# Three mLSTM heads written out instead of looped, and ScalarE's output copy moved ahead of the exponentials in its slot

**Trace summary.** How to read it: one execution, slowest core, us unless ns; L and a number is a source line. 1 busy time by engine, 2 the same in 40 slices (tenths; PEclk the granted TensorE clock), 3 DMA queues, 4 the chain that set the end, 5 groups by cost and what they waited for, 6 DMA issues and landing times.

```text
span 1749.4 us, 23113 instructions
## 1 busy us (share of the span) xinstructions
PE 1729.9 (99%) x7964; PEld 1432.8 (82%) x7964; DVE 1373.0 (78%) x1753; ACT 964.7 (55%) x1344; POOL 20.0 (1%) x33
## 2 busy tenths in 40 slices
PE   9999999999999999999999999999999999999997
PEld 7888888888888888888888788878888888888886
DVE  7557786687967777778887788778878988888876
ACT  7535554455556566655555455545555565564553
POOL 0000000000000000000000000000000000000000
PEclk9999999999999999999999999999999999999999
DMA  9757666565664444456656565656565656666675
GB/s 385 239 178 235 215 195 206 194 200 193 214 209 143 156 151 142 142 170 216 209 185 214 189 216 173 217 185 221 180 215 207 216 185 211 217 221 211 217 262 183
DMA packets 98348, 354.93 MB, mean 203 GB/s; under 512 B 10688, under 2 KB 11200, under 8 KB 97472
## 3 DMA queue, kind: packets, MB, share of 16 engines
q1 hardware_dynamic: 94480, 336.96, 57.3%
q10 hardware_dynamic: 3760, 16.52, 2.7%
HBM read 347.67 MB, written 5.77 MB: 202 GB/s over the span
## 4 chain that ended last, share of the span: by engine, by line
PE 97%; DVE 1%; ACT 1%; issue 0%; DMA 0%; SPq 0%; DVEq 0%; POOLq 0%; POOL 0%; ACTq 0%
PE acc_a L772 12%; PE acc_a L774 12%; PE acc_a L773 12%; PE acc_b L772 11%; PE acc_b L774 11%; PE acc_b L773 11%; PE bank_xy L772 4%; PE bank_xy L774 4%; PE bank_xy L773 4%; PE bank_z L772 2%; PE bank_z L773 2%; PE bank_z L774 2%; PE bank_v L772 2%; PE bank_v L774 2%; PE bank_v L773 2%; PE bank_z L1119 1%
## 5 line engine op out<-in xcount | busy, mean ns | idle before, releaser
L1831 DVE TENSOR_TENSOR w_split<-w_raw,w_split 128x1024 fp32r<-128x1024 f32 x471 | 572.5, 1228 | 210.1 <-ACT w_split L1306 200.1
L1306 ACT ACTIVATE w_split<-w_raw 128x1024 fp32r<-128x1024 f32 x470 | 492.8, 1056 | 323.2 <-PE acc_b L774 148.5
L772 PE MATMUL acc_a<-w_split,lhs_hi 128*128 128x512 f32 x892 | 351.0, 393 | 0.2 <-DVE w_split L1831 0.2
L774 PE MATMUL acc_a<-w_split,lhs_lo 128*128 128x512 f32 x892 | 348.0, 390 | 0.0
L773 PE MATMUL acc_a<-w_split,lhs_hi 128*128 128x512 f32 x892 | 347.7, 390 | 0.0
L772 PE MATMUL acc_b<-w_split,lhs_hi 128*128 128x512 f32 x814 | 320.2, 393 | 0.0
L774 PE MATMUL acc_b<-w_split,lhs_lo 128*128 128x512 f32 x814 | 317.2, 390 | 0.0
L773 PE MATMUL acc_b<-w_split,lhs_hi 128*128 128x512 f32 x814 | 316.9, 389 | 0.0
L774 PEld LDWEIGHTS acc_a<-w_split,lhs_lo 128*128 128x128 f32 x892 | 167.4, 188 | 35.9 <-issue 0.2
L772 PEld LDWEIGHTS acc_a<-w_split,lhs_hi 128*128 128x128 f32 x892 | 167.5, 188 | 33.2 <-issue 1.3
L773 PEld LDWEIGHTS acc_a<-w_split,lhs_hi 128*128 128x128 f32 x892 | 167.6, 188 | 30.9
(11 more groups left out here) (513 smaller groups left out, 2375.7 us busy)
## 6 DMA issues: line engine op xcount, KB each, us to landing
w_raw<-in_w_all SPq DMA_DIRECT2D x614, 512.0 KB
m_s_lo<-s_lo_kept ACTq DMA_DIRECT2D x4, 1536.0 KB, 8.1
wide<-in_x SPq DMA_DIRECT2D x8, 512.0 KB, 10.6
xres<-in_x ACTq DMA_DIRECT2D x8, 512.0 KB, 5.4
out_y<-wide SPq DMA_DIRECT2D x8, 512.0 KB, 3.6
gained_x<-in_x_cols_first SPq DMA_DIRECT2D x6, 512.0 KB, 8.2
toe<-in_toe_bias ACTq DMA_DIRECT2D x4, 512.0 KB, 6.0
gain_f<-in_final_norm_gain ACTq DMA_DIRECT2D x1, 2048.0 KB, 10.2
```

The lines of the kernel that those rows point to most:

```text
L772: pe.matmul(dst, a[0], b[0], start=start, stop=False)
L774: return pe.matmul(dst, a[1], b[0], start=False, stop=stop)
L1306: act.activation(w_hi[:, cols], w_raw[:, cols], ACT.Copy).then_inc(hi_done, 1)
L1831: dve.tensor_tensor(w_lo[:, cols], w_raw[:, cols], w_hi[:, cols].bitcast(F32), ALU.subtract).then_inc(lo_done, 1)
```

**Old kernel.**

| what | value |
|---|---|
| median of 3 runs | 1749.76 us (1749.44 to 1752.56) |
| profiled execution | 1751.2 us |
| its span | 1749.4 us |
| mean granted TensorE clock | 0.996 |
| TensorE busy | 1729.9 us (99%) |
| VectorE busy | 1373.0 us (78%) |
| ScalarE busy | 964.7 us (55%) |
| chain that ended last | TensorE 97%, VectorE 1%, ScalarE 1% |
| weights and rest, mean | 203 GB/s |

**Reference program.**

```python
proj = rmsnorm(x) @ w_in                      # 4096 x ~15400: m_q m_k m_v m_o m_z ... a_q ... a_z
# mLSTM, four heads, v width 512, q and k width 256
qk  = silu(causal_conv(m_q, m_k))
s   = (q @ k.T) * exp(dlog - m_t)             # "score products", decayed
num = s @ v                                   # "numerator"
h   = num / max(|sum(s)|, exp(-m_t))
y_m = rmsnorm(sigmoid(m_o) * h) * silu(m_z)
# attention, four groups of four heads, two tiles of 128 tokens each
p_b = softmax(q @ k_b.T * scale + bias)       # b: compressed, selected, window
o   = sum_b gate_b * (p_b @ v_b)
y_a = o * silu(a_z)
out = rmsnorm(x + concat(y_m, y_a) @ w_out)
```

**Modification.** Two edits. First, the loop over heads 0 to 2 becomes a Python loop on TensorE, ScalarE and VectorE, so that the three bodies stand one behind the other in the program, with constants in place of register values; VectorE's helper that counts chained waits through the loop (`chain.enter`, `chain.leave`, `HEAD_LINKS`) is no longer needed. SyncE's and GpSimd's loops stay. Second, in ScalarE's map of an attention group the entries of `outputs` are listed ahead of those of `exponentials`.

```diff
 # TensorE
-            with pe.Fori(0, HEADS_M - 1) as h:
+            for h in range(HEADS_M - 1):
                 gates(h)
                 keys(h)
             gates(HEADS_M - 1)
 # ScalarE, group_pieces(g)
                 entries = [(start + QUERIES, lambda: transposed(
                     g + T_AQ, lambda i: q_hi[:, 2 * i:2 * i + 2, :], query_banks(g)))]
+                for j, (_, _, u) in enumerate(BATCHES):
+                    entries.append((start + UNIT0 + UNIT_STEP * u + 5, lambda j=j: outputs(j)))
                 for u in range(UNITS):
                     entries.append((start + UNIT0 + UNIT_STEP * u + 1, lambda u=u: exponentials(u)))
...
                 entries.append((start + GATE_COLUMNS, gate_columns))
-                for j, (_, _, u) in enumerate(BATCHES):
-                    entries.append((start + UNIT0 + UNIT_STEP * u + 5, lambda j=j: outputs(j)))
                 for u in range(UNITS):
                     entries.append((start + UNIT0 + UNIT_STEP * u + 3, lambda u=u: weights_hi(u)))
 # ScalarE
-            with act.Fori(0, HEADS_M - 1) as h:
+            for h in range(HEADS_M - 1):
                 gates(h, behind=keys_two(h))
                 keys(h)
 # VectorE
-            with dve.Fori(0, HEADS_M - 1) as h:
-                chain.enter(h, HEAD_LINKS)
+            for h in range(HEADS_M - 1):
                 gates(h, behind=keys_two(h))
                 keys(h)
-            chain.leave(HEADS_M - 1)
```

More of the change, by code:

```diff
@@ L2611, in _ @@
                            ).then_inc(fr_done, 1)
-HEAD_LINKS = 1 + 2 + 4
 def buckets(dist):
```

**Outcome.** Faster: a run takes 0.69% less time than it did.

| | before | changed |
|---|---|---|
| median of 4 runs | 1750.38 us (1749.44 to 1752.56) | 1738.36 us (1738.14 to 1739.46) |
| span of the profiled execution | 1749.4 us | 1736.5 us |
| mean granted TensorE clock | 0.996 | 0.998 |

The ratio is 0.9931 (95% interval 0.9914 to 0.9948): 12.0 us, 0.7%, faster. The forecast was 1737.4 us.

What follows compares the result with a forecast made beforehand. TensorE bounds the kernel, busy 1729.9 us of a 1749.4 us span. Heads 8.6 and attention 3.8 us sum to 12.4 us, taking the median from 1749.76 to 1737.4 us; range 1734.5 to 1743.5.

Steps and rivals of the forecast that it cites:

- The heads: mLSTM head loop: without the jumps back, heads 1 and 2 lose their extra 4.49 and 4.12 us, gain 8.61 us.
- VectorE's two gaps: VectorE right behind the jump into heads 1 and 2: idle for 2.83 us, a little later for 2.96 us.
- the late `sw_lo`: VectorE's numerator input in heads 1 and 2: comes late, so TensorE starts the numerator 2.50 us late in head 1.
- the cover of 1.12 us: Head 3: `sw_lo` ends at 1320.65, TensorE comes at 1321.77; heads 1 and 2 should regain this margin.
- heads 0 and 3 are what heads 1 and 2 become: Head loop: nothing is late next, as TensorE has no such wait in heads 0 and 3; gain 8.61 us.
- So the jump costs VectorE: Start of head 1: two gaps less head 3's true wait of 2.25 us, 3.54 us put down to the jump.
- the two rules of the Trainium skill: VectorE's jump: compare-and-branch of about 108 ns, against a stall until a target out of the window is fetched; second favoured.
- The 108 ns: Skill's compare-and-branch time: by it alone six jumps are worth at most 0.7 us, the written-out heads nothing.
- Attention: Group slots 11 and 15: ScalarE's copy ahead of the exponentials ends TensorE's waits, gain 3.8 us.
- 1.64 us for head 1: Behind TensorE's idle time at head 1's numerator: granted clock falls to 0.54, costing 1.64 us.
- The rival with fetches in straight code: Written-out heads: fetch stalls make numerators late, 4.3 us each; all four 1754.6 us; chance 0.04 one or two, 0.02 all.
- no gap of "issue" over 1.2 us on VectorE: Sign of being right: VectorE's idle time given to no other engine stays at 1.2 us or less.

Runs made afterwards that it cites:

- e1: Kernel before with only the three head loops (TensorE, ScalarE, VectorE) written out, attention order kept: 1742.04 us against 1750.36, ratio 0.9959.
- e4: Kernel before with only TensorE's and ScalarE's head loops written out, VectorE's loop kept: 1751.81 us against 1750.36, ratio 1.0006.
- e2: Kernel before with only ScalarE's attention order changed, all loops kept: 1746.01 us against 1750.36, ratio 0.9979.
- e5: Kernel before with VectorE's head loop split into three hardware loops of one pass each, without jump back: 1742.92 us against 1751.52, ratio 0.9950.
- e8: Kernel before, loops kept, with 16 unused small memsets ahead of VectorE's head loop: 1742.74 us against 1751.52.
- e9: Kernel before, loops kept, with 4 unused small memsets ahead of VectorE's head loop: 1752.70 us against 1751.50, ratio 1.0012.
- e7: Kernel before, loops kept, with 64 unused small memsets ahead of VectorE's head loop: 1743.06 us against 1751.52.
- e11: Kernel before, loops kept, with the change's attention order and 16 unused memsets ahead of VectorE's loop: 1738.46 us against 1751.50, ratio 0.9927.
- e3: Kernel before with only VectorE's head loop written out, TensorE's and ScalarE's loops kept: 1742.88 us against 1750.36, ratio 0.9966.

**Why the prediction was right, point by point.**

- **The heads.** Forecast 8.61 us, measured 9.13 in the head times and 8.3 between medians of e1. The mechanism held link by link: VectorE's two gaps, the late `sw_lo`, TensorE's idle time, the cover of 1.12 us (1.13 now). The step that was short is "heads 0 and 3 are what heads 1 and 2 become": all three heads, head 0 too, became 0.17 us shorter than head 0 was. e1 and e4, where TensorE's loop is gone, have 172.42 for it, and e2 and e5, where it is kept, 172.6: these 0.5 us go with TensorE's loop. Whether they are its jumps or its register instructions no run separates.
- **What I called the cause.** "So the jump costs VectorE" was right as an account and wrong as a rule. A jump inside the window costs nothing that shows (e8), one out of it costs two fetches on VectorE's path (before, e9). So the two rules of the Trainium skill that the prediction set against each other don't exclude each other. The 108 ns themselves no run shows: the trace's record of VectorE's branch lasts 0.06 us. I could have seen the packets in the gaps before I predicted.
- **Attention.** Forecast 3.8 us; 3.75 in the spans, 4.4 between medians (e2). The start of the kernel took 0.3 us longer in the changed profile (the first transposes, L814, at 66.7 against 66.4 us), so it was some 4.0. Nothing came late behind it, as worked out.
- **The clock.** I carried 1.64 us for head 1 as if it came each time. It is a draw. In e2 TensorE idles for 2.59 us in head 1 and 2.31 us in head 2 (timeline), and the clock stays in the first and is at half in the second (windows behind them):

```profile
966.33 0.49 PE L772 MATMUL bank_xy<-mv_hi,sw_hi 128*128 128x512 f32 x1 [2.59 <-DVE sw_lo L2327]
...
1141.56 0.49 PE L772 MATMUL bank_xy<-mv_hi,sw_hi 128*128 128x512 f32 x1 [2.31 <-DVE sw_lo L2327]
```

```profile
966.00:969.50 3.50, 3.17 (x17) 2.73 (x18) 3.47 (x5) 0.09 (x1) 0.00 (x0) 1.00 0.56 192
1145.00:1149.00 4.00, 4.00 (x12) 3.23 (x13) 2.48 (x3) 1.06 (x1) 0.00 (x0) 0.50 0.10 42
```

  The first cost 175.5 - 172.6 = 2.9 us, the second 5.9. The term is between 0 and about 3.5 us for each gap. The sum was near because the profile that I forecast from was near the middle of these draws. That part of the hit was luck.
- **The rival with fetches in straight code.** It didn't come: TensorE waits in none of the four heads. The prediction's sign of being right, no gap of "issue" over 1.2 us on VectorE, was not met all the same (VectorE's waits from 783 to 1320 us in the changed kernel):

```profile
DVE m_t_raw L2107 <- issue: 6.0, 9, 1.4
```

  These are nine gaps of up to 1.4 us ahead of L2107, which waits for a weight transfer, and in e7 and e11 the like gaps are put down to that transfer. TensorE never waits for them, so the sign was a bad one. They aren't fetches: no packet of q14 is under way in any of the nine. The written-out bodies are fetched too, with six packets from 945 to 1355 us, and none of them holds up the path.
- **From one execution to the median.** 12.4 us forecast, 12.9 between the two spans, 12.0 between the medians.

**What to carry to other kernels.**

When an engine idles right behind a loop's jump and the profile names no releaser, look whether instruction packets fall into the gap, and count the blocks between the loop's top and its end, waits and register instructions counted in: a loop that just reaches over one block more can be cured by writing it out or by moving it a few instructions along. It matters on the engine that works ahead for the bottleneck with little cover, not on the others. And a copy that frees a buffer goes ahead of work in the same slot that waits anyway: look for an engine that idles, then works, and only then does what somebody waits for.

**What was not expected.**

- A short stall of TensorE can be followed by half the clock, or not, at the same length: 2.59 us of idle time with the clock kept at 1.00, 2.31 us with it at 0.50 (e2). The stalls in the attention (0.7 us each) were never followed by it.
- That shows in the spread. The kernels with both gaps ran from 1747.3 to 1754.7 us (the kernel before, 21 runs of one comparison) and 1746.9 to 1753.9 (e4; e9 1751.9 to 1755.5); those in which TensorE doesn't wait for `sw_lo` stay within 2.4 us (e3: 1742.17 to 1744.51, the widest; e1: 1741.65 to 1742.18; e8: 1742.46 to 1743.13; the changed one: 1738.14 to 1739.46). Taking the stall away bought repeatability as well.
- A fetch on demand held VectorE for 2.7 to 3.4 us, at packets that took a fraction of that: in the first gap of the kernel before (959.99 to 962.81) the packet starts at 960.88 and takes 0.31 us. A transfer of 1.5 MB (`m_s_lo`) is on its way at that time; whether it lengthens the fetch wasn't tried.
